# Low parts of streamed weights: all computed by VectorE after the value pieces

**Profile.** One profiled execution on the slowest core, in us unless ns is written; L12 is line 12 of the kernel. 1 busy time (PEld: TensorE's weight loads), 2 busy tenths in 40 slices (PEclk: granted clock), 3 DMA queues, 4 the chain that ended last, 5 costly groups with the idle time before them and its releaser, 6 DMA issues.

```text
span 687.1 us, 6620 instructions; the slowest of 8 cores (676.8 to 687.1 us)
## 1 busy us (share of the span) xinstructions
PE 591.6 (86%) x2642; PEld 453.4 (66%) x2642; DVE 491.6 (72%) x376; ACT 404.7 (59%) x319; POOL 151.2 (22%) x63
## 2 busy tenths in 40 slices
PE   2899999997899887858899999999887878878795
PEld 1588869975688665446676767777665656556574
DVE  2615209867466796578879798989887877768776
ACT  3524341365652686166868688787766666666662
POOL 0732538305258377200000000000000000000190
PEclk9999999999997999879999999999999999999998
DMA  8984334989789999959999999999999999999970
GB/s 255 330 277 166 107 108 158 314 265 330 249 261 342 334 327 324 327 181 323 343 343 343 351 326 339 346 344 344 327 348 343 339 346 328 351 337 343 345 240 31
DMA packets 28639, 201.60 MB, mean 293 GB/s; under 512 B 3192, under 2 KB 3192, under 8 KB 4928
## 3 DMA queue, kind: packets, MB, share of 16 engines
q1 hardware_dynamic: 28384, 199.96, 86.3%
q0 software_dynamic: 224, 1.21, 0.5%
HBM read 200.63 MB, written 0.52 MB: 293 GB/s over the span
## 4 chain that ended last, share of the span: by engine, by line
PE 41%; DMA 27%; DVE 18%; ACT 8%; issue 3%; POOL 2%; DVEq 0%; SPq 0%; ACTq 0%; POOLq 0%
DVE w_lo L443 14%; DMA raw_last<-in_weights 10%; DMA raw_late<-in_weights 10%; ACT w_hi L962 7%; DMA raw_tail<-in_weights 5%; PE psum L611 4%; PE psum L613 3%; PE psum L612 3%; PE psum L568 3%; DMA raw<-in_weights 3%; PE psum L553 3%; PE psum L555 3%; PE psum L554 3%; PE psum L569 3%; POOL w_lo L443 2%
## 5 line engine op out<-in xcount | busy, mean ns | idle before, releaser
L568 PE MATMUL psum<-w_hi,near 128*128 128x512 f32 x400 | 167.8, 420 | 41.1 <-DVE w_lo L443 39.8
L569 PE MATMUL psum<-w_lo,near 128*128 128x512 f32 x400 | 159.2, 398 | 0.0
L443 DVE TENSOR_TENSOR w_lo<-raw,w_hi 128x2048 fp32r<-128x2048 f32 (+2 forms) x51 | 118.1, 2324 | 51.9 <-ACT w_hi L962 51.8
L962 ACT CAST w_hi<-raw 128x2048 fp32r<-128x2048 f32 (+2 forms) x65 | 120.8, 1873 | 55.7 <-DMA raw<-in_weights 21.5
L443 DVE TENSOR_TENSOR w_lo<-raw_late,w_hi 128x2048 fp32r<-128x2048 f32 (+1 forms) x56 | 130.4, 2340 | 32.1 <-ACT w_hi L962 32.0
L962 ACT CAST w_hi<-raw_late 128x2048 fp32r<-128x2048 f32 x58 | 110.2, 1907 | 41.8 <-DMA raw_late<-in_weights 17.6
L568 PEld LDWEIGHTS psum<-w_hi,near 128*128 128x128 f32 x400 | 76.2, 191 | 83.4 <-DVE w_lo L443 50.8
L443 DVE TENSOR_TENSOR w_lo<-raw_last,w_hi 128x2048 fp32r<-128x2048 f32 (+1 forms) x48 | 107.5, 2252 | 19.3 <-ACT w_hi L962 19.1
L962 ACT CAST w_hi<-raw_last 128x2048 fp32r<-128x2048 f32 x48 | 91.2, 1909 | 37.2 <-DMA raw_last<-in_weights 17.5
L443 POOL TENSOR_TENSOR w_lo<-raw_late,w_hi 128x640 fp32r<-128x640 f32 (+1 forms) x9 | 27.5, 3064 | 380.9 <-ACT w_hi L962 380.6
L443 POOL TENSOR_TENSOR w_lo<-raw,w_hi 128x2048 fp32r<-128x2048 f32 (+2 forms) x19 | 74.4, 3932 | 90.9 <-ACT w_hi L962 90.8
(11 more groups left out here) (201 smaller groups left out, 749.2 us busy)
## 6 DMA issues: line engine op xcount, KB each, us to landing
raw<-in_weights SPq DMA_DIRECT2D x61, 1024.0 KB, 12.7
raw_late<-in_weights SPq DMA_DIRECT2D x60, 1024.0 KB, 18.0
raw_last<-in_weights SPq DMA_DIRECT2D x49, 1024.0 KB, 25.6
raw_tail<-in_weights SPq DMA_DIRECT2D x9, 1024.0 KB, 31.4
raw<-in_x SPq DMA_DIRECT2D x4, 1024.0 KB, 11.1
raw<-in_weights SPq DMA_DIRECT2D x4, 768.0 KB, 4.7
probs<-in_weights SPq DMA_DIRECT2D x2, 1024.0 KB, 10.4
raw<-in_weights SPq DMA_DIRECT2D x4, 256.0 KB, 28.1
```

Of the source, the lines that this page charges most:

```text
L443: engine.tensor_tensor(lo[:, cols], raw_of(n)[:, cols], hi[:, cols].bitcast(F32), ALU.subtract)\
L568: nc.tensor.matmul(psum[:, bank, :], own[:, k, :], hi[:, cols], start=k == 0, stop=False)
L569: mm = nc.tensor.matmul(psum[:, bank, :], own[:, k, :], lo[:, cols], start=False, stop=k == last_k)
L962: nc.scalar.copy(parts_of(at)[0], raw_of(at)).then_inc(hi_done, 1)
```

**Starting point.**

| what | us |
|---|---|
| median of 3 timed executions | 688.03 (687.97 to 688.99) |
| span of the profiled execution, slowest core (core 1) | 687.1 |
| spans of the other cores | 676.8 to 686.6 |
| TensorE busy | 591.6 (86%) |
| VectorE busy | 491.6 (72%) |
| ScalarE busy | 404.7 (59%) |
| GpSimd busy | 151.2 (22%) |
| HBM traffic over the span | 293 GB/s |
| chain that ended last: TensorE / DMA / VectorE / ScalarE / GpSimd | 41 / 27 / 18 / 8 / 2% |

**Reference program.**

```python
mix = jnp.concatenate([y_pool, y_conv, y_dsa, y_nsa], axis=-1)
x = _layernorm(DN_ALPHA * x + mix @ w_out[l], ln1_g[l], ln1_b[l])
gate, up = jnp.split(x @ w_gate_up[l], 2, axis=-1)
x = _layernorm(DN_ALPHA * x + (jax.nn.silu(gate) * up) @ w_down[l], ln2_g[l], ln2_b[l])
# D_MODEL 2048, SEQ 512, D_FF 5632, float32; y_conv is
# a * sigmoid(gate), a causal depthwise convolution, LayerNorm, silu, a pointwise matmul
```

**Change tried.** The low parts that were shared at column 1408 (14 `out` pieces, 6 `down` pieces) are computed by VectorE over all 2048 columns, and so are the pieces `cg` and `ca` 1 and 3, which GpSimd computed whole. GpSimd keeps `sk`, `wk`, `ck`, `cv`, `dq` and `v`, and its other work. A piece's low part now has one engine, so its readers wait for one semaphore.

```diff
-def pool_from(n):
-    kind, i = STREAM[n]
-    if kind in ("sk", "wk", "ck", "cv", "dq", "v") or (kind in ("cg", "ca") and i % 2 == 1):
-        return 0
-    if kind == "out" and i >= 2 or kind == "down" and n not in BLOCKED and i >= D_FF // P - 8:
-        return PIECE - POOL_SHARE
-    return WORDS[n]
-
-POOL_SHARE = 640
-POOL_FROM = {n: pool_from(n) for n in SPLIT}
-BY_POOL = [n for n in SPLIT if POOL_FROM[n] < WORDS[n]]
-BY_VECTOR = [n for n in SPLIT if POOL_FROM[n] > 0]
+def by_pool(n):
+    return STREAM[n][0] in ("sk", "wk", "ck", "cv", "dq", "v")
+
+BY_POOL = [n for n in SPLIT if by_pool(n)]
+BY_VECTOR = [n for n in SPLIT if not by_pool(n)]
...
             if n in POOL_NO:
                 eng.wait_ge(lo_pool, POOL_NO[n] + 1)
-            if n in VECTOR_NO:
+            else:
                 eng.wait_ge(lo_vector, VECTOR_NO[n] + 1)
...
-            engine.tensor_tensor(lo[:, cols], raw_of(n)[:, cols], hi[:, cols].bitcast(F32), ALU.subtract)\
-                .then_inc(done, 1)
+            engine.tensor_tensor(lo, raw_of(n), hi.bitcast(F32), ALU.subtract).then_inc(done, 1)
...
-            low_through(AT["ca", 3])
+            low_through(AT["v", 3])
...
-            low_through(AT["out", 13])
...
-            low_through(AT["out", 15])
...
-            low_through(LAST - 2)
```

More of the change, by code:

```diff
@@ L438, in parts_of, with low_part @@
             return w_hi[:, slot, 0:WORDS[n]], w_lo[:, slot, 0:WORDS[n]]
-        def low_part(eng, engine, n, cols, done):
+        def low_part(eng, engine, n, done):
             hi, lo = parts_of(n)
             eng.wait_ge(hi_done, SPLIT_NO[n] + 1)
-            engine.tensor_tensor(lo[:, cols], raw_of(n)[:, cols], hi[:, cols].bitcast(F32), ALU.subtract)\
-                .then_inc(done, 1)
+            engine.tensor_tensor(lo, raw_of(n), hi.bitcast(F32), ALU.subtract).then_inc(done, 1)
         def x1_part(b, part):
@@ L513, in low_through @@
                     at = BY_POOL[done[0]]
-                    low_part(pool, nc.gpsimd, at, slice(POOL_FROM[at], WORDS[at]), lo_pool)
+                    low_part(pool, nc.gpsimd, at, lo_pool)
                     done[0] += 1
-            low_through(AT["ca", 3])
+            low_through(AT["v", 3])
             pool.wait_ge(hT_ready, 1)
@@ L1169, in low_through @@
                     at = BY_VECTOR[done[0]]
-                    low_part(ve, nc.vector, at, slice(0, POOL_FROM[at]), lo_vector)
+                    low_part(ve, nc.vector, at, lo_vector)
                     done[0] += 1
```

**Forecast.** The prediction took the chain from a landed piece over its high and low part to TensorE as the bound. 3 + 2.3 + 0.7 = 6 us less gave 682.0 us, range 677.0 to 686.8.

**After the run.** The kernel now needs 1.3% less time.

The changed kernel took 680.12 us (median of 4 executions), the kernel before 688.0 us. The ratio of after to before is 0.9866, with a 95% interval of 0.9833 to 0.9898: 9.2 us less (688.0 x 0.0134), between 7.0 and 11.5. Executions in which the cores of a die ran at a lower granted clock are left out of this ratio and of every comparison here, though one of them is among the 4 of that median; this leaves one execution for two of the experiments, and of one experiment's profile only cores 6 and 7 are read.

What follows compares the result with a forecast made beforehand.

Steps and rivals of the forecast that it cites:

- That time won before the end of the layer norm reaches the end: Before about 290 us: time won lets transfers, stalled by a full ring around the layer norm, continue earlier; up to 8 us.
- The turns in the output projection, 3 us net: Output projection: VectorE and GpSimd don't overlap; 0.8 us saved on five of 14 pieces, 4 us, less 1 us.
- The convolution pieces, 2.3 us: Last convolution piece: GpSimd's 4.60 us on the chain become 2.29 on VectorE, idle then; 2.3 us less.
- The tail, 0.7 us: In the tail: one low part of 2.99 us becomes 2.29; 0.7 us less.
- The other side, VectorE's new waits ahead of the softmax steps: VectorE waits for odd convolution pieces before softmax, plus 0.6 us per output piece, 8 us: about 692 us; slower, chance 0.09.

**Why the prediction was right in its sum and wrong in a step.**

The forecast was 682.0 us, made up of 3 us in the output projection, 2.3 us for one convolution piece and 0.7 us in the tail; 680.12 us was measured.

**The main cause.** VectorE and GpSimd take turns. While GpSimd subtracts one SBUF tile from another, VectorE's own subtractions and its scaling of the probabilities stand still: a low part took 4.50 us instead of 2.29, the scaling 3.52 instead of 0.49. Where low parts and softmax follow each other (the convolution projections), TensorE's idle time fell from 8.74 us to 3.45. By TensorE's waits 3.8 us of these 5.3 were for softmax steps that VectorE finished late, and 1.5 us for the low parts that GpSimd itself computed, in 4.6 us instead of 2.29. With GpSimd subtracting something that nobody reads beside the changed kernel, the idle time was 8.60 us again; with the four low parts merely told late, by fills of 1.67 to 1.95 us on GpSimd, it was 4.04.

**That time won before the end of the layer norm reaches the end: right.** From the layer norm's output to the end the cores took 385.5 us before and 385.55 after (medians). The transfers are at a share of 1.00 from 305 to 640 us, and the time they lost between the value projection and the end of the layer norm fell by 7.4 us on the slowest core. The prediction saw this loss around the layer norm alone; most of it lay in the convolution projections, where their share was 0.88 and became 0.97.

**The turns in the output projection, 3 us net: right in kind, a little large.** TensorE's idle time from the turned convolution input to the layer norm's output fell by 2.4 us, from 15.18 to 12.76. With the shared pieces alone moved it fell by 2.7 us, and 12 subtractions of 640 columns by GpSimd for nobody added 7.0 us to the changed kernel's. TensorE waited for low parts of output pieces eight times, 9.2 us, in the kernel before and five times, 7.0 us, after (slowest cores); the forecast had counted five pieces with 0.8 us to gain on each.

**The convolution pieces, 2.3 us: the step that failed.** The prediction took one piece, the last, from the chain of waits and said that VectorE is idle then, so that 4.60 us would become 2.29. VectorE was idle only until 191.86 us and then stood behind GpSimd until 194.21, its two low parts taking 6.70 us instead of 4.58; and TensorE waited only 0.35 us for that piece. The prediction named the taking of turns for the output projection and left it out 40 us earlier, where GpSimd's operations are three times as long. The trace of before had it in plain sight: four operations of 4.5 to 5.1 us, each with a VectorE operation beside it that was far too long. Measured were 5.3 us instead of 2.3, and the mechanism named for the 2.3, a slow part that is waited for, made 1.5 us of TensorE's waits in the kernel before, over all four pieces, and 0.6 us in the run that only told the four parts late. With the convolution pieces alone moved, the idle time there was 3.45 us, as in the whole change, and the kernel took 681.8 us, in one execution.

**The tail, 0.7 us: not found.** Behind the layer norm the medians differ by 0.05 us, and single cores lie between 383.1 and 389.2, so 0.7 us could hide there. The high parts of the last piece but one, the kernel before and then the kernel after, by the timeline:

```profile
667.40 2.19 ACT L1151 CAST w_hi<-raw_tail 128x512 fp32r<-128x512 f32 x4 [0.80 <-PE psum L613]
```

```profile
660.05 2.19 ACT L1140 CAST w_hi<-raw_tail 128x512 fp32r<-128x512 f32 x4 [0.61 <-DMA raw_tail<-in_weights]
```

Before, ScalarE waited for TensorE there; after, it waits for the transfer. Faster low parts would then end in a wait for data; that this is where the 0.7 us went was not tried.

**The other side, VectorE's new waits ahead of the softmax steps: did not come.** The prediction feared that VectorE would wait for the odd convolution pieces ahead of the softmax steps, and that 0.6 us more in each output piece would cost up to 8 us. From 151 to 177 us VectorE of the changed kernel never idles for more than 1.12 us ahead of a low part, and where a softmax step comes behind one, it follows at once. In the output projection TensorE's idle time fell.

**How the sum came out.** The idle time explains 5.3 + 2.4 = 7.7 us, inside the 7.0 to 11.5 of the interval; the forecast 6. The convolution term was 3 us too small, the others together 1.3 us too large. That the forecast came so near is in part luck: the errors lie on opposite sides, and the reason named for the convolution term gives 1.5 of its 5.3 us. The remaining microsecond or so of the ratio's middle is not explained: TensorE's busy time in the convolution stretch was 1.45 us less, on cores whose granted clock there lay between 0.96 and 0.99 instead of 0.91 and 0.99, which the change is not shown to have caused.

The Trainium skill, SBUF — State Buffer, section "SBUF: two separate sides", says of the ports that VectorE and GpSimd share: "an exclusive lock, not a bandwidth split", held for a whole instruction by whoever starts first. The trace agrees: 4.50 us is what was left of GpSimd's operation (159.09 - 156.73 = 2.36 us) and 2.14 us more.

**What to carry to other kernels.**

Before work on SBUF tiles is shared between VectorE and GpSimd, look at the durations of VectorE's operations beside GpSimd's: where a 0.49 us operation takes 3.52, the two engines work as one, and GpSimd's part can hold VectorE for up to its full length, twice that of VectorE's own (4.59 us to 2.29). Compare busy times only after that, since waiting of this kind counts as busy: here VectorE took over work and its busy time fell. Having found such a mechanism in one stage, look for it in every stage in which the change acts.

**What the runs showed of the hardware.**

An operation on two elements per partition pays in full: one on 128x2 values (`cmp_r`) took 1.55 us beside GpSimd's 640 columns in the kernel before and 0.16 us in the changed kernel. Not every operation is held: the softmax step that reads PSUM and one SBUF tile took 0.68 us in the middle of a GpSimd operation of 5.08 us, as it does alone, and the reciprocal behind it, on 128x1 values in SBUF, 0.17 us. Nor does every GpSimd operation hold VectorE: beside 11 fills, from 156.53 us on, a low part took its usual 2.29 us.

The Trainium skill, SBUF — State Buffer, section "Who interferes with whom", has both: a VectorE operation with two SBUF inputs contends with a GpSimd operation that reads SBUF and not with one that only writes it, and one with at most one SBUF input and outside the two-port modes does not contend. The traces agree, with 2.29 us beside the fills and 0.68 us beside the subtraction.
